# S5 scan stage: an earlier copy of the second tile's states, input tables turned by direction, and Toeplitz transfers ahead of those of y

### What is the reference?

```python
u = x @ w_in
# 64 groups of 16 channels, 64 complex states each, two directions
h[t] = lam_bar * h[t-1] + b_bar @ u[t]        # forward, and on flipped u backward
y = Re(c @ h)                                 # summed over the two directions
y = gelu(y + d_skip * u)
y = y * sigmoid(y @ w_glu + b_glu)
m = y @ w_out
```

### What was edited?

Four edits. In ScalarE's stream the states of the second tile (n = 1) are copied before the activation of the first tile instead of after it. The first tile's bl is turned bank by bank as it is made: the banks of PSUM and the copies follow the direction first and the real or imaginary part second (for all tiles), the waits of the first tile are split in four, and its start_state begins when the two copies of the first direction are there. In the DMA queue, place_toeplitz(n) stands before ungroup_y(n - 1), and the second gate weights are loaded right after the last Toeplitz transfers. On VectorE the last tile's diagonal is made after the first level of the scan instead of after the way up.

```diff
--- before.py
+++ after.py
@@ -1354,14 +1354,15 @@
                     put_u(2)
                 if 1 <= n < KT - 1:
                     regroup_u(n + 1)
+                place_toeplitz(n)
+                if n == KT - 1:
+                    load_glu(1)
                 if n >= 1:
                     ungroup_y(n - 1)
-                place_toeplitz(n)
                 if 1 <= n < KT - 2:
                     put_u(n + 2)
                 if n + 4 < KT:
                     load_w(n + 4)
-            load_glu(1)
             ungroup_y(KT - 1)
             s.wait_ge(S["out_done"], KT)
             s.dma_start(k.early.rearrange("p (k c) -> p k c", c=HALF), k.w_out_rows[0][:, 0:4, 0:HALF]).then_inc(S["early"], 16)
@@ -1422,7 +1423,8 @@
                     ins.then_inc(S["c_turned"], 1)
 
             def turn_bl(n):
-                t.wait_ge(S["bl"], (n + 1) * BL)
+                if n >= 1:
+                    t.wait_ge(S["bl"], (n + 1) * BL)
                 if n == 0:
                     t.wait_ge(S["c_kept"], 8)
                 elif n == 1:
@@ -1431,10 +1433,12 @@
                     t.wait_ge(S["kern_rows_done"], n)
                     t.wait_ge(S["cl_fw"], (n - 1) * CLF)
                 for m in range(4):
+                    if n == 0:
+                        t.wait_ge(S["bl"], BL // 4 * (m + 1))
                     if m >= 2:
                         t.wait_ge(S["min_kept"], 4 * n + m - 1)
                     for q in range(4):
-                        ri, dp = m // 2, (m % 2) * 4 + q
+                        ri, dp = m % 2, (m // 2) * 4 + q
                         ins = t.transpose(ps[:, 2 + m % 2, q * P:(q + 1) * P],
                                           bl[:, ri, dp, :, :].rearrange("p s c -> p (s c)"), k.ident[:, :])
                     ins.then_inc(S["bl_turned"], 1)
@@ -1458,10 +1462,12 @@
 
             def start_state(n):
                 t.wait_ge(S["u_grouped"], 16 * L * (n + 1))
-                t.wait_ge(S["min_kept"], 4 * (n + 1))
+                t.wait_ge(S["min_kept"], 4 * (n + 1) if n else 2)
                 if n == 0:
                     t.wait_ge(S["b_kept"], 4)
                 for m in range(4):
+                    if n == 0 and m == 2:
+                        t.wait_ge(S["min_kept"], 4)
                     if n >= 1:
                         t.wait_ge(S["state_kept"], 4 * (n - 1) + m + 1)
                     for dp in (2 * m, 2 * m + 1):
@@ -1606,7 +1612,7 @@
                     a.wait_ge(S["in_done"], 4 * n)
                 for m in range(4):
                     a.wait_ge(S["bl_turned"], 4 * n + m + 1)
-                    a.activation(minm[:, m // 2, (m % 2) * 4:(m % 2) * 4 + 4, :].rearrange("p a c -> p (a c)"),
+                    a.activation(minm[:, m % 2, (m // 2) * 4:(m // 2) * 4 + 4, :].rearrange("p a c -> p (a c)"),
                                  ps[:, 2 + m % 2, :], ACT.Copy).then_inc(S["min_kept"], 1)
 
             def keep_kern_rows(n):
@@ -1717,13 +1723,16 @@
                     place_c(n + 1)
                 if n == 1:
                     keep_y(0)
+                if n == 1:
+                    keep_state(n)
                 gelu(n - 1)
                 if n >= KT - 2:
                     for kk in (range(5) if n == KT - 2 else range(5, 7)):
                         split_y(kk)
                 if n == KT - 1:
                     split_glu(1)
-                keep_state(n)
+                if n > 1:
+                    keep_state(n)
             keep_y(KT - 1)
             gelu(KT - 1)
             split_y(KT - 1)
@@ -1907,9 +1916,11 @@
                     return add2()
 
                 last = halves(False, lambda d: v.wait_ge(S["in_done"], 4 * n + 2 * (d + 1)))
+                if n == KT - 1:
+                    turned_diagonal(n)
                 for lv in range(1, LV):
                     last = whole(lv, False, last)
-                if n >= 2:
+                if 2 <= n < KT - 1:
                     turned_diagonal(n)
                 for lv in range(LV - 2, 0, -1):
                     last = whole(lv, True, last)
```

### What does the profiler show before the change?

One profiled execution on the slowest core, in us unless ns is written; L12 is line 12 of the kernel. 1 busy time (PEld: TensorE's weight loads), 2 busy tenths in 40 slices (PEclk: granted clock), 3 DMA queues, 4 the chain that ended last, 5 costly groups with the idle time before them and its releaser, 6 DMA issues. The chain is left out here.

```text
span 2759.2 us, 40511 instructions
## 1 busy us (share of the span) xinstructions
PE 2560.7 (93%) x13124; PEld 2145.8 (78%) x13124; DVE 1833.4 (66%) x3173; ACT 812.1 (29%) x1376; POOL 830.0 (30%) x606
## 2 busy tenths in 40 slices
PE   6787699999999999978999999997899999999996
PEld 5576587878888888866888888886687888888884
DVE  7799617666666666583667666667675666666667
ACT  3223314433333232213222323222133233322220
POOL 2968410433333332412111111110034333323340
PEclk8899899999999999999999999998999999999998
DMA  4333314134443443412010111000413444434341
GB/s 136 89 101 103 96 31 153 46 100 135 129 125 106 127 124 106 145 56 66 24 39 23 38 30 36 25 23 16 152 43 103 116 136 123 120 112 138 107 130 61
DMA packets 388063, 246.16 MB, mean 89 GB/s; under 512 B 23936, under 2 KB 370176, under 8 KB 387072
## 3 DMA queue, kind: packets, MB, share of 16 engines
q1 hardware_dynamic: 387968, 244.92, 29.8%
HBM read 227.10 MB, written 17.76 MB: 89 GB/s over the span
## 5 line engine op out<-in xcount | busy, mean ns | idle before, releaser
L928 DVE TENSOR_TENSOR h<-h,ps 128x512 f32<-128x512 f32 x320 | 219.2, 686 | 150.0 <-PE ps L537 149.7
L2142 POOL TENSOR_TENSOR w_lo<-w_raw_plain,w_hi 128x1024 fp32r<-128x1024 f32 x38 | 93.0, 2455 | 553.0 <-ACT w_hi L62 553.0
L2170 PE MATMUL ps<-aT_hi,w_hi 128*128 128x512 f32 x624 | 250.6, 402 | 3.9 <-DVE hg_q_raw L2431 2.0
L2170 PE MATMUL ps<-aT_hi,w_lo 128*128 128x512 f32 x624 | 245.5, 394 | 0.0
L2170 PE MATMUL ps<-aT_lo,w_hi 128*128 128x512 f32 x624 | 244.2, 391 | 0.0
L1041 POOL TENSOR_TENSOR s5o_w_sets_plain<-s5o_w_sets_plain 128x512 f32<-128x512 f32 x100 | 137.4, 1379 | 221.9 <-DMA s5o_w_sets_plain<-in_ffn_w_in_dram 221.9
L1041 POOL TENSOR_TENSOR hgo_w_sets_plain<-hgo_w_sets_plain 128x512 f32<-128x512 f32 x100 | 136.4, 1369 | 223.6 <-DMA hgo_w_sets_plain<-in_ffn_w_in_dram 223.6
L479 PE MATMUL ps<-aT_hi,s5o_w_sets 128*128 128x512 f32 x640 | 202.9, 393 | 0.0
L479 PE MATMUL ps<-aT_hi,hgo_w_sets 128*128 128x512 f32 x640 | 202.8, 393 | 0.0
L537 PE MATMUL ps<-s5o_w_hi,s5o_hid_hi 128*128 128x512 f32 x352 | 138.6, 394 | 14.1 <-DVE aT_lo L865 13.5
L62 ACT ACTIVATE s5o_w_sets<-s5o_w_sets_plain 128x512 fp32r<-128x512 f32 x152 | 92.7, 627 | 182.9 <-POOL s5o_w_sets_plain L1041 155.6
(11 more groups left out here) (386 smaller groups left out, 6346.7 us busy)
## 6 DMA issues: line engine op xcount, KB each, us to landing
s5o_w_sets_plain<-in_ffn_w_in_dram SPq DMA_DIRECT2D x208, 256.0 KB, 3.3
hgo_w_sets_plain<-in_ffn_w_in_dram SPq DMA_DIRECT2D x208, 256.0 KB, 3.3
w_raw_plain<-in_hg_w_in_dram SPq DMA_DIRECT2D x40, 512.0 KB, 4.0
s5o_w_sets_plain<-in_ffn_w_in_dram SPq DMA_DIRECT2D x96, 128.0 KB, 2.8
hgo_w_sets_plain<-in_ffn_w_in_dram SPq DMA_DIRECT2D x96, 128.0 KB, 2.7
s5o_w_lo_plain<-in_ffn_w_out_dram SPq DMA_DIRECT2D x11, 1024.0 KB, 5.1
hgo_w_lo_plain<-in_ffn_w_out_dram SPq DMA_DIRECT2D x11, 1024.0 KB, 5.1
h<-in_x_dram SPq DMA_DIRECT2D x4, 1024.0 KB, 9.2
```

The source lines that it names most:

```text
L928: v.tensor_tensor(to, to, ps[:, 4 + m % 4, :], ALU.add).then_inc(S["out_acc"], 1)
L2142: g.tensor_tensor(w_lo[b][:, :, :], w_raw[b][:, :, :], w_hi[b][:, :, :].bitcast(F32), ALU.subtract).then_inc(E[f"w_lo_done{b}"], 1)
L2170: ins = t.matmul(ps[:, half, :], w[b][:, kk, :], x[:, kk, cols], start=(kk == 0 and q == 0), stop=(kk == KT - 1 and q == 2))
```

### How long did it take before?

| | |
|---|---|
| measured, median of three | 2761.36 us |
| profiled execution | 2760.96 us, its span 2759.2 us |
| TensorE busy | 2560.7 us (93%) |
| VectorE busy | 1833.4 us (66%) |
| ScalarE busy | 812.1 us (29%) |
| GpSimd busy | 830.0 us (30%) |
| mean granted TensorE clock | 0.963 |

### What was predicted before the run?

The S5 stage, filling the first 340 us with nothing later overlapping it, was taken to move the whole kernel. Terms of -9.4, -1, +8.6, +4 and +2 gave about +4 us: 2765 us predicted, range 2754 to 2772.

### Did it help?

Run time stayed within half a per cent, up by 0.35%.

The kernel after takes 2771.11 us (median of seven runs, 2766.86 to 2774.49), beside 2762.53 us for the kernel before (median of seven, 2758.34 to 2763.53). The ratio is 1.0035, with a 95% interval of 1.0025 to 1.0045: slower by 0.35% (the two medians alone, 8.6 us apart, give 1.0031). So all of the difference between these two executions is made in the stage that the change touches. TensorE's busy tenths in the first five slices of the page are 6, 8, 7, 7 and 5 after, and 6, 7, 8, 7 and 6 before.

The account below looks back on a forecast made before the run.

Parts of the forecast that it names:

- The early states: S5 stage, second tile: copying its states before the first activation starts the third tile's state products 9.4 us earlier.
- an earlier weight split: S5 stage: the only part of turning the tables by directions said to reach the path, a gain of about 1 us.
- Turning the tables by direction: First tile: first states start some 5 us earlier, but the first Toeplitz kernel waits for GpSimd; about 1 us gained.
- The first state products: Start of the S5 stage: turned tables let the first states start some 5 us earlier, mostly not reaching the path.
- The queue's cost up to the seventh tile: DMA queue, Toeplitz ahead of y: 8.6 us lost at the seventh tile, about 4 us together in the four before.
- the last tile's term: Last tile: early diagonal spares most delay, but y leaves behind Toeplitz and gate transfers; 1 to 3 us more, 2 summed.
- a change within 0.2%: Whole kernel: time within 0.2% of before, chance 0.48, against 0.17 for faster and 0.35 for slower.

### Why the prediction's total came out too low

The main cause of the measured outcome: from the third tile on, the new order of the DMA queue keeps each finished y behind Toeplitz transfers, which wait for VectorE's diagonal (at the last tile, where it is made early, they do not) and take some 5.4 us of their own, and ScalarE, which works in order, stands before the activation of that y with the states of the next tile behind it. The kernel after took 2771.11 us against 2762.53 before (ratio 1.0035). With y put first again from the third tile on, and nothing else changed, it took 2751.11 us, beside 2760.71 for the kernel before (ratio 0.9958).

- **The early states gain what was forecast, but only together with the second tile's Toeplitz transfers.** It was said that copying the second tile's states ahead of the first activation starts the third tile 9.4 us earlier, with 1 us more from an earlier weight split. The state products started 11.0 us earlier (121.04 against 132.02). With this copy alone put back behind the first activation the kernel took 2779.97 us, 8.9 more than the kernel after. With the queue wholly as before and the early copy kept, nothing was gained (2760.01 us beside 2760.71), because TensorE then waited 7.74 us for the second tile's Toeplitz matrix. The prediction took the gain for that of the move alone; that the new queue order makes room for it stands nowhere in its sum.
- **Turning the tables by direction reaches the path only a little.** About 1 us was given to it, since GpSimd holds the first Toeplitz kernel. That kernel's products ended 2.0 us earlier (90.42 against 92.37), and TensorE had still waited 2.51 us for GpSimd before them. The first state products, forecast some 5 us earlier, start 3.9 us earlier (49.8 against 53.7), and 2.0 of that are left behind the wait for GpSimd. ScalarE is free for the second tile's states 1.6 us earlier (120.30 against 121.88). Neither the turned tables nor the early last diagonal was tried alone; with both of them and the early states in, and only the queue as before, the kernel took 2760.01 us.
- **The queue's cost up to the seventh tile was sized about right.** It was put at 8.6 us for the seventh tile and 4 for the four before it, together 12.6. In the trace the shift of the kernel after against the kernel before goes from -11.0 us at the third tile's state products to -6.3 at the sixth tile's states (251.80 against 258.14) and +2.7 at the seventh's (289.12 against 286.38): 4.7 and 9.1 us, together 13.7. The waits of ScalarE behind it are 4.95 us in the four tiles and 9.04 at the seventh. For the 4 us the prediction gave no working, and part of their agreement is luck: in the kernel with y first from the third tile on, 2.1 us of the shift are lost over the same four tiles too, so that the queue's own part there is 2.6 us. At the seventh tile nothing is issued behind the Toeplitz write until its diagonal is there at 269.53, and a y copied at 266.24 leaves at 274.99. The Trainium skill says in "DMA: Bandwidth & Descriptors", in the section "Anatomy of one DMA — SWDGE (gpsimd) path", that DMA engines do not wait on semaphores and that any such wait is made by the issuing sequencer ahead of the dispatch. The trace agrees: SyncE issued its transfers in their order, with the wait for the diagonal ahead of them.
- **The step that failed is the last tile's term.** It was given "about 1 to 3 us more", 2 in the sum, on the ground that the earlier diagonal spares it most of the delay. It cost 5.0 us: the shift goes from +2.7 to +7.7 us at TensorE's last products across the chunks, which end at 333.63 instead of 325.98. The diagonal was early (299.51, ahead of the y at 303.68), so that this part of the step held. But the write of the y of the tile before, copied at 303.68, was issued at 305.46, 1.8 us late, and from there 11.2 us went by to the activation instead of 8.2 (301.06 to 309.24 before). The trace points to the gate weights, which had gone out half a microsecond ahead of this write: its eight reads could start only 5.7 us after it, against 2.9 at the tile before, where the same Toeplitz reads but no gate weights stood ahead of y and 8.4 us went by to the activation. These 3.0 us were not in the sum. With y put first at the last tile alone, ahead of the Toeplitz transfers and of the gate weights, the kernel took 2766.92 us, 4.2 less than the kernel after, with intervals that just overlap. How much of this belongs to the gate weights and how much to the place in the queue was not tried apart; the trace gives 3.0 and 1.8. The path was also named loosely: what TensorE waits for ahead of its last products is the split of the y one tile earlier still, the sixth, which stands in ScalarE's order behind the activation of the seventh. The activation of the seventh sets the time either way.
- **The total.** The terms came to +4 us, with a change within 0.2% as the likeliest case; the two spans differ by 7.6 and the medians by 8.6. In the trace the gain is 0.6 us more than forecast, the tiles up to the seventh cost 1.1 more, and the last tile 3.0 more: its term is most of what was missing. The 1.0 us between the spans and the medians lies within what runs of one kernel differ by.

### What carries over to other kernels?

Ahead of moving a transfer forward in an in-order queue, ask when its own inputs are there and how long it holds the queue: what it overtakes pays for both, here 3.3 us for the missing diagonal and 5.4 us for the Toeplitz transfers themselves. An order that is right for the one tile where a long wait is being removed can be wrong for all others, so make it for that tile alone. When two moves are made together, do each without the other: here the early states with the old queue order were worth nothing (2760.01 us beside 2760.71), the new queue order without the early states was a loss of 0.7% (2779.97), and both, with the new order limited to the second tile, were a gain of 0.4% (2751.11).

### What did the runs show that was not expected?

An idle wait of TensorE can cost more than its length. In the kernel with the old queue and the early states, the 16 products within the chunks took 3.79 us after a wait of 7.74, against 2.05 us where nothing was waited for; the granted clock was 0.50 from 135.3 to 139.2. The same is seen in the kernel after, in the busy time by stretch (columns: us; busy time and count for TensorE, its weight loads, VectorE, ScalarE and GpSimd; granted clock; DMA share; GB/s):

```profile
302.00:306.20 4.20, 4.19 (x25) 3.09 (x23) 3.92 (x17) 1.09 (x2) 0.00 (x0) 1.00 0.59 125
306.20:321.10 14.90, 0.00 (x0) 0.00 (x0) 11.85 (x32) 4.42 (x6) 2.35 (x2) 0.68 0.37 106
321.10:325.10 4.00, 3.94 (x9) 3.15 (x10) 0.00 (x0) 1.41 (x3) 4.00 (x3) 0.50 0.02 4
325.10:333.00 7.90, 7.90 (x85) 7.22 (x85) 0.00 (x0) 0.00 (x0) 0.67 (x1) 1.00 0.00 0
```

Before the wait the granted clock is 1.00, that is 2.4 GHz; behind the idle 14.9 us it is 0.50, or 1.2 GHz, for 4 us in which nine products pass, and then full again. The Trainium skill's "TensorE: Matmul & The Clock Gate", in the section on the clock gate, has the array at half rate after it was idle and at full rate once it is busy. The trace agrees with these two levels. The half rate did not decide between the two kernels here: from the gate products to the end of the last products across the chunks it is 12.5 us after (321.16 to 333.63) and 12.2 before (313.74 to 325.98). The kernel before has such half-rate stretches too, one after 6.3 us of idle time (granted clock 0.50 from 306.2 to 310.6) and one behind the wait of 1.75 us (0.50 from 314.1 to 317.4).

TensorE's wait of 14.97 us in the kernel after is for a y that had been ready for long. The sixth y is activated at 284.48, but its split follows only at 317.64, behind the activation of the seventh, and the gate products that want it start at 321.16. Whether a split of the sixth y ahead of that activation would gain anything was not tried.
